# Seven ring slots for gathered expert rows instead of eight, with a third out-projection chunk kept on chip

**Profiler page.** The page is one execution under the profiler, slowest core; times in us unless marked ns, Lnnn a source line. Parts: engine busy times, 40 slices in busy tenths (PEclk is TensorE's granted clock), DMA queues, the critical chain, the costliest instruction groups (busy, mean ns, idle before and its releaser), DMA issues.

```text
span 3429.8 us, 40772 instructions
## 1 busy us (share of the span) xinstructions
PE 2476.7 (72%) x11840; PEld 1380.2 (40%) x11840; DVE 2210.7 (64%) x5469; ACT 1115.4 (33%) x3461; POOL 1196.1 (35%) x1028
## 2 busy tenths in 40 slices
PE   7786689567785778856797577957788577755554
PEld 6583346223562335523464234623356233511111
DVE  3376657785578655776577765777557865685444
ACT  3215332253323532244322533235332353222222
POOL 0002533334233442334423353324523344344443
PEclk8797989889897889979898798978999689977776
DMA  7046989989898998989999898998999899899997
GB/s 316 6 193 270 415 353 409 402 356 420 347 418 360 380 406 348 419 354 417 395 366 409 343 417 355 405 388 349 420 360 419 356 382 410 348 392 375 420 420 317
DMA packets 174944, 1254.79 MB, mean 366 GB/s; under 512 B 20185, under 2 KB 20313, under 8 KB 23521
## 3 DMA queue, kind: packets, MB, share of 16 engines
q0 software_dynamic: 147456, 1073.81, 77.2%
q1 hardware_dynamic: 25056, 172.66, 12.3%
q10 hardware_dynamic: 2176, 5.36, 0.4%
HBM read 1247.56 MB, written 4.19 MB: 365 GB/s over the span
## 4 chain that ended last, share of the span: by engine, by line
PE 36%; DMA 29%; DVE 16%; issue 9%; ACT 8%; POOL 1%; DVEq 0%; POOLq 0%; ACTq 0%; SPq 0%
DMA ring<-in_uv,expert_used 20%; PE expert_sum L749 13%; PE bank L489 9%; DMA chunk<-in_weights 9%; DVE ring L1394 7%; PE bank L481 6%; ACT diag L987 2%; PE bank L495 2%; POOL ring L441 1%; PE bank L582 1%; ACT h_raw L983 1%; DVE conv L1145 1%; ACT h_raw L980 1%; PE bank L670 1%; PE bank L669 1%
## 5 line engine op out<-in xcount | busy, mean ns | idle before, releaser
L441 POOL DMA_INDIRECT ring<-in_uv,expert_used x1024 | 1195.8, 1168 | 2201.9 <-PE expert_sum L749 1758.1
L749 PE MATMUL expert_sum<-ring,diag 128*64 128x512 f32 x4096 | 1223.1, 729 | 616.8 <-ACT diag L987 616.6
L1394 DVE CUSTOM_DVE_ANT_0 ring<-ring,x_pair 128x1024 f32<-128x1024 f32 x1024 | 1229.9, 1222 | 570.5 <-DMA ring<-in_uv,expert_used 563.4
L749 PEld LDWEIGHTS expert_sum<-ring,diag 128*64 128x64 f32 x4096 | 300.8, 157 | 1307.6 <-issue 766.7
L980 ACT ACTIVATE h_raw<-h_raw 128x2 f32<-128x2 f32 x512 | 104.3, 204 | 1440.3 <-DVE h_raw L1394 1438.9
L987 ACT ACTIVATE diag<-const,h_raw 128x64 f32<-128x64 f32 x1024 | 298.5, 338 | 4.3 <-ACT h_raw L983 2.5
L983 ACT ACTIVATE h_raw<-h_raw,gate_used 128x1 f32<-128x1 f32 x1024 | 245.6, 286 | 17.6 <-ACT h_raw L980 1.0
L489 PE MATMUL bank<-oT,chunk 128*128 128x128 f32 x1824 | 223.9, 285 | 25.2 <-DMA chunk<-in_weights 24.3
L489 PEld LDWEIGHTS bank<-oT,chunk 128*128 128x128 f32 x1824 | 217.4, 200 | 55.9 <-DMA chunk<-in_weights 38.6
L489 PE MATMUL bank<-o_cat,chunk 128*128 128x128 f32 x1376 | 176.9, 291 | 54.3 <-DMA chunk<-in_weights 54.3
L489 PEld LDWEIGHTS bank<-o_cat,chunk 128*128 128x128 f32 x1376 | 169.2, 204 | 86.0 <-DMA chunk<-in_weights 76.2
(11 more groups left out here) (237 smaller groups left out, 2568.3 us busy)
## 6 DMA issues: line engine op xcount, KB each, us to landing
chunk<-in_weights SPq DMA_DIRECT2D x137, 1024.0 KB, 9.2
ring<-in_uv,expert_used POOLq DMA_INDIRECT x1024, 11.7
ring<-in_weights SPq DMA_DIRECT2D x15, 1024.0 KB, 22.2
o_cat<-in_xT SPq DMA_DIRECT2D x8, 512.0 KB, 14.4
kept<-in_weights SPq DMA_DIRECT2D x4, 1024.0 KB, 19.1
x<-in_x SPq DMA_DIRECT2D x8, 512.0 KB, 4.1
out<-o_cat ACTq DMA_DIRECT2D x8, 512.0 KB, 6.4
sub_keys<-in_sub_keys ACTq DMA_DIRECT2D x1, 1024.0 KB
```

Source lines behind the costliest of these rows:

```text
L441: pool.indirect_dma_start(out=ring[:, (j % RING) * 2 * D:(j % RING + 1) * 2 * D], out_offset=None, in_=io["uv"], in_offset=bass.IndirectOf ...
L749: mm = pe.matmul(expert_sum[i][c * SPAN:(c + 1) * SPAN, :], diag[:, (j % DIAGS) * SPAN:(j % DIAGS + 1) * SPAN], ring3[:, j % RING, D + i * ...
L1394: dve.tensor_tensor_reduce(u, u, x_pair[:, (j % 2) * D:(j % 2 + 1) * D], 1.0, 0.0, ALU.mult, ALU.add, h_raw[:, j:j + 1]).then_inc(dotted.s ...
```

**Timings so far.**

- median of 3 runs: 3432.12 us (3429.33 to 3446.46)
- the profiled execution: 3431.6 us, span 3429.8 us
- PE, DVE, ACT, POOL busy: 72%, 64%, 33%, 35%
- DMA: 1254.79 MB, mean 366 GB/s
- of it, queue of the gathers: 1073.81 MB
- of it, queue of the weights: 172.66 MB
- chain that ended last: PE 36%, DMA 29%, DVE 16%, issue 9%, ACT 8%

**Task.**

```python
mix = hybrid_mixer(h, ...)          # in-projection, sliding-window attention and
                                    # gated DeltaNet, out-projection (w_out, 1024 x 1024)
h = layer_norm(ALPHA * h + mix, ln1_g, ln1_b)
ffn = peer_ffn(h, ...)
h = layer_norm(ALPHA * h + ffn, ln2_g, ln2_b)

def one_block(xb):                  # 128 tokens
    q = (xb @ w_query).reshape(L, PEER_HEADS, 2, PEER_QUERY_DIM // 2)
    s = einsum('lhpd,hpkd->lhpk', q, sub_keys)
    ...                             # top 16 of 16 x 16 pairs, for each of 8 heads
    u = expert_u[expert]            # 128 experts for each token, 1024 floats each
    v = expert_v[expert]
    h = gelu(einsum('ld,lhkd->lhk', xb, u), approximate=False)
    return einsum('lhk,lhkd->ld', (h * gate), v)
```

**Modification.** The ring has seven slots. One slot (2 x 1024 floats in each partition) is as large as one chunk (8 x 256 floats); the space is now held by out-projection chunk 2 for good, so 18 chunks are streamed. The load of x for a block moves to the streamed chunk that now comes first in the out-projection. In the first block the experts of eight gathers are still staged first, since they are staged in pairs, and the early chunks have nine places and not ten.

```diff
-RING = 8
+RING = 7
+FIRST = RING + 1
...
-KEPT = (0, 1, IN_CHUNKS, IN_CHUNKS + 1)
+KEPT = (0, 1, IN_CHUNKS, IN_CHUNKS + 1, IN_CHUNKS + 2)
 STREAMED = [c for c in range(CHUNKS) if c not in KEPT]
 EARLY = 2 + RING * 2 * D // (KT * W)
...
                 for s, c in enumerate(STREAMED):
-                    if c == IN_CHUNKS + 2:
+                    if c == IN_CHUNKS + 3:
                         sp.wait_ge(*rows_staged.at(n, 0))
...
-                by_pair(expert_used, pos_hi, 0, RING).then_inc(first_staged, 1)
+                by_pair(expert_used, pos_hi, 0, FIRST).then_inc(first_staged, 1)
...
-            stage_experts(0, 0, RING)
+            stage_experts(0, 0, FIRST)
```

**Predicted.** The prediction took fetched bytes to bound the seven repeated blocks, with DMA breaks around the two norms. It summed 3432 - 9 (chunk bytes) + 35 (pauses) + 8 (hiccups) = 3466 us, range 3420 to 3520.

**Outcome.** Run time went up by 1.4%.

The changed kernel takes 3479.18 us (median of 4 runs, 3474.61 to 3495.17) against 3430.72 us before, measured beside it (4 runs, 3423.06 to 3446.46). The ratio is 1.0144, with a 95% interval of 1.0095 to 1.0193: 48 us slower. All ratios here are estimates from the runs with a 95% interval; they differ by up to 0.15% from the quotients of the medians.

The account below looks back on a forecast made before the run.

Parts of the forecast that it names:

- the pauses: Two short breaks per block, around out-projection with first norm and around second norm; DMA share 0.82, about 22 us unused.
- 8 us of hiccups: Steady stretches: a pair's second gather waits for the pair three back, so DVE hiccups show, perhaps 1 us per block.
- 35 us on the missing slot in the pauses: When consumers pause, DMA runs dry one gather sooner: about 5 us per block, 35 us in seven.
- The kernel is bound by bytes in the repeated blocks: Seven repeated blocks: fetched bytes set the pace, DMA share 1.01 at 414 GB/s from 1742 to 1862 us; PE, DVE slack.
- Crediting half of the chunk's bytes, 9 us: One 1.05 MB load fewer in each of seven blocks: 18 us at most, only half credited as gain.
- the emptiest stretch: 1720 to 1740 us, DMA share 0.64, just after the load at 1705 us that effectively goes.
- One gather of 2.5 us per pause: In each pause of the consumers, seven slots let DMA run dry 2.5 us sooner than eight.
- A margin that is nearly gone in the steady stretches: With seven slots, six gathers are 15 us of bandwidth; consumption plus shortest landing, 5.5 us, is about 14 us.
- The rival, that landing is only queueing and seven slots keep the DMA as full: Landing time is mostly queueing behind other gathers, so every removed byte counts: 3415 us.

**Why the prediction came out on the right side, and where its terms missed.**

The forecast was 3466 us, slower, with a range of 3420 to 3520; measured are 3479 us against 3431. The direction and the cause were foreseen. The sizes of the single terms were not: by the DMA time left unused, the cost in the pauses was put too high and that between them too low. That the sum comes as close as it does is partly luck.

**Main cause: the missing slot, through the second gather of each pair.** Slots come free by pairs, since one diagonal step serves two gathers. With eight slots both gathers of a pair wait for the pair four back; with seven the second one waits for the pair three back. Seven slots with all weights streamed as before took 3487.8 us against 3427.2, ratio 1.0182. Eight slots with only that one wait made stricter took 3492.1 us, ratio 1.0175; eight slots with the first gather's wait made stricter in the same way took 3434.8 us, ratio 1.0011. These two kernels do not separate one gather less in flight in the pauses of DVE and PE from a later issue between the pauses: the stricter second wait brings both, the stricter first wait neither. The prediction named this wait, but priced it at 8 us of hiccups and put 35 us on the missing slot in the pauses. What the runs show is that the held-back gather costs the time. That DMA then runs dry sooner when DVE and PE are late is a reading of the profiles, in which the median landing fell from 11.8 to 9.6 us and the unused DMA time of the seven repeated blocks (one minus the busy share, times the length) rose from 148 to 197 us, while those blocks lengthened by 48.

**A wait that the prediction did not mention: the turn between blocks.** 128 gathers are not a multiple of seven slots, so the first gather of a block waits until nearly all sums of the old block are done, 12.9 us at the turn looked at. It adds little: from gather 120 of a block to gather 16 of the next, the seven turns took 585 us before, 591 in the changed kernel and 592 with seven slots and all weights streamed. The kernel with eight slots and the stricter second wait has no such wait, took 582 us there and lost as much in all.

**The kernel is bound by bytes in the repeated blocks: right, but only in some stretches.** With one query chunk not loaded (its products read another chunk on chip), whose load falls into a stretch with the DMA full, the kernel took 3407.2 us against 3430.4, 23 us less (ratio 0.9927, 0.9905 to 0.9949). The eight removed loads are 8.4 MB, about 20 us at 420 GB/s. They are worth their full time. The full stretches here show 411 to 420 GB/s. The Trainium skill, "DMA: Bandwidth & Descriptors", section "Where 436 GB/s comes from", puts the ceiling of the 16 ports of the on-chip memory at 435 GB/s together, and the rates measured here lie below it. The same section says that for transfers between HBM and on-chip memory the HBM side binds, at about 358 GB/s for one core; the 420 GB/s measured here, with one core at work, lie above that, and the measurement decides.

**Crediting half of the chunk's bytes, 9 us: not borne out with eight slots.** With eight slots and the out-projection chunk's loads left out (its products then read another chunk on chip), the kernel took 3431.2 us against 3427.2, ratio 1.0000 (0.9976 to 1.0025): it brought nothing that can be measured, and a gain of 9 us lies just outside the interval. The reason given, that the load vanishes just before the emptiest stretch, was right, and carried through it gives zero. In the block looked at, in both kernels, the chain of waits from the last products of the out-projection over the first norm to the start of the queries holds no transfer, for 27.8 and 27.4 us. Some 17.5 us less loading in seven blocks (7.3 MB at 420 GB/s) turned into 19 us more unused DMA time around the first norm (67.9 to 86.8 us). In the change as a whole the unused time there was as large: 88.2 us. The whole change is 9 us below the slot alone (3479.2 and 3487.8), but both intervals are half a per cent wide to each side, so whether the chunk gives something back beside seven slots stays open.

**The cost of the slot, 35 us in pauses and 8 us in hiccups: too small in sum, and its pauses too large.** The slot alone, with all weights streamed as before, cost 60.6 us by the medians (44 to 81 by the interval), where the sum had 43. One gather of 2.5 us per pause was an overestimate of the pauses: with seven slots alone the unused time rose by 4.9 us around norm 1 and 9.6 us around norm 2 in seven blocks, together 14.5 of the 35 forecast. The stretches between them, held to be nearly safe, lost 14.5 us of DMA time more (-8.9 to 5.6), where 8 had been forecast for hiccups. That profiled run was shorter than the median run of its kernel: its seven blocks are 35.2 us longer than before, of which these two parts make 29. The profiled run of the kernel with eight slots and the stricter second wait is nearer its median. Its blocks are 55.1 us longer, with 10.2 us more unused DMA time in the pauses and 21.3 us more between them. The remaining 24 us are no unused time by this measure, and the runs do not show to which stretches they belong.

**A margin that is nearly gone in the steady stretches: right, and it fits the curve.** The estimate was 15 us of bytes for six gathers against a round trip of 14. In the changed kernel a turn of the chain takes 15.0 to 15.6 us, still the time of the bytes: in the quiet last block the DMA holds 413 GB/s (420 before), and that block grows only from 335.0 to 341.6 us. With six slots a turn takes 16.5 us where the chain was followed and 17.4 us on average in the last block, the rate there falls to 366 GB/s, and the kernel takes 3697 us. From eight slots to seven costs 48 us with the chunk kept, from seven to six 218; some 26 of these lie at the turns between blocks.

**The rival, that landing is only queueing and seven slots keep the DMA as full: half true.** The median landing did fall from 11.8 to 9.6 us, so about 2.2 us of it was queueing. But the kernel did not come out at this rival's 3415 us: the slot alone cost 61 us. By the unused DMA time, which rose from 148 to 197 us, that queue is what carries the DMA over late pairs of DVE and PE.

**What to carry to other kernels.**

Count a ring in the unit in which its slots come free: look up which finished step each new transfer waits for, and compare that round trip with the time of the bytes that are meanwhile in flight (here three pairs, 15 us of bytes, against a turn of 16.5 us with six slots). Here the two were close, and one slot less cost little and the next one much.

In this kernel a removed transfer was worth its bytes only where it lay in a stretch with the DMA full. Before you give up buffers for a chunk kept on chip, choose the chunk by where its load falls: here leaving out one load was worth 23 us, and another of the same size nothing that could be measured.

**What the runs showed that I had not expected.**

The steepness: from eight to seven slots 48 us, from seven to six 218 us, though each removes one of the same 1.05 MB gathers from flight.

And how exactly a stretch hides its bytes: with 8.4 MB less moved, 3431 us and 3407 us, by nothing but which chunk of the weights was left out.
